# Keeping 3 MB of expert 29's gate and up rows in place of 2 MB of the last down rows, with the last five loads in halves

## The edit

`kept` now holds three quarters (chunks 5 to 7, 3 MB) of the second gate and up load of expert 29, so that load 87 of 96 brings only its first quarter. The first MB of `kept` is asked for right after the two loads of expert 0, the other two where the kept down rows were. The last down load is whole again. The last five loads come in halves, and the very last in a half and two quarters. Small buffers (`glu`, `lin`, `yr`, `pickgT`, `gT`, `fin`, `spare`) move to other places to make room. Constants: `EXPERTS` is 32, `ESLOT` 4, `QUARTERS` 4, `GU_LOADS` 2, `EXPERT_LOADS` 3, `CH` 8.

```diff
@@ -76,9 +76,11 @@
 TURNS = PAIRS // UNROLL
-KEPT = D // 2 // P
+KEPT = 3
+KEPT_EXPERT = EXPERTS - 3
 REFILL_END = 3 * ESLOT
 LOAD_TURNS = (PASS_LOADS - ESLOT - REFILL_END) // TURN_LOADS
+KEPT_LOAD = GU_LOADS + EXPERT_LOADS * (KEPT_EXPERT - 1) + 1
 BIAS_TURN = 3
@@ -238,13 +240,11 @@
         hs = take(2 * D).rearrange("p (t n) -> p t n", t=2)
-        gl = take(2 * D)
-        hT = gl.rearrange("p (c k) -> p c k", c=CH)
-        fin = gl.rearrange("p (t n) -> p t n", t=2)
-        gl = gl[:, 0:D]
+        hT = take(2 * D)
+        gl, glu, lin = hT[:, 0:D], hT[:, D:D + 512], hT[:, D + 512:2 * D]
+        hT = hT.rearrange("p (c k) -> p c k", c=CH)
         xg = take(CH * P).rearrange("p (c j) -> p c j", c=CH)
-        spare = arena[:, at[0]:at[0] + D]
-        glu, lin, sg, act = [take(512) for _ in range(4)]
+        kept = [take(2 * D)]
         gfin = take(D)
@@ -254,11 +254,15 @@
         braw = [rows[32 * n:32 * n + EXPERTS, :] for n in (1, 2)]
-        yr = take(512)
-        pickgT = take(2 * P)
-        gT = take(2 * P)[0:EXPERTS, :]
-        kept = take(KEPT * D)
+        sg, act = [take(512) for _ in range(2)]
+        tail_kept = at[0]
+        kept += [take(2 * D) for _ in range(KEPT - 1)]
         assert at[0] <= tail
+        pickgT = wr[:]
+        gT = kst[0:EXPERTS, K_LT:K_LT + 2 * P]
+        yr = kst[:, K_FM:K_FM + 512]
+        fin = more[:, 0:2 * D].rearrange("p (t n) -> p t n", t=2)
+        spare = more[:, 2 * D:3 * D]
...
@@ -497,17 +501,29 @@
+            def part_of(idx, rows, q0, q1, arrived):
+
+                part = slice(q0 * QWIDTH, q1 * QWIDTH)
+                sp.dma_start(eslot(idx)[:, part], rows[:, part]).then_inc(arrived, 16)
+
             def last_loads(base):
-                for idx in range(PASS_LOADS - ESLOT, PASS_LOADS):
-                    if idx == PASS_LOADS - ESLOT:
-                        whole_load(idx, base, 1)
-                        continue
+                for idx in range(REFILL_END + LOAD_TURNS * TURN_LOADS, PASS_LOADS):
+                    left = PASS_LOADS - 1 - idx
+                    whole = wide_loaded[idx % ESLOT]
                     slot_free(idx, base)
-                    rows = rows_of(idx - GU_LOADS, 1) if idx < PASS_LOADS - 1 else down_rows(EXPERTS - 1)
-                    parts = QUARTERS if idx < PASS_LOADS - 1 else QUARTERS // 2
-                    for q in range(parts):
-                        quarter_of(idx, rows, q, wide_loaded[idx % ESLOT] if q == parts - 1 else end_loaded[idx % ESLOT][q])
+                    rows = rows_of(idx - GU_LOADS, 1) if left else down_rows(EXPERTS - 1)
+                    if idx == KEPT_LOAD:
+                        part_of(idx, rows, 0, QUARTERS - KEPT, whole)
+                    elif left > ESLOT:
+                        part_of(idx, rows, 0, QUARTERS, whole)
+                    else:
+                        part_of(idx, rows, 0, 2, half_loaded[left])
+                        if left:
+                            part_of(idx, rows, 2, QUARTERS, whole)
+                        else:
+                            part_of(idx, rows, 2, 3, s_third)
+                            part_of(idx, rows, 3, QUARTERS, whole)
...
@@ -544,10 +558,12 @@
                 sp.dma_start(eslot(idx), gate_up_rows(0, idx)).then_inc(wide_loaded[idx], 16)
+            kept_rows = gate_up_rows(KEPT_EXPERT, 1)
+            sp.dma_start(kept[0], kept_rows[:, EWIDTH - 6 * D:EWIDTH - 4 * D]).then_inc(s_kept, 16)
             mixer_slots_free(0, 4)
...
             sp.wait_ge(s_mg, 4)
-            sp.dma_start(kept, down_rows(EXPERTS - 1)[:, EWIDTH // 2:EWIDTH]).then_inc(s_kept, 16)
+            sp.dma_start(arena[:, tail_kept:tail_kept + 4 * D], kept_rows[:, EWIDTH - 4 * D:EWIDTH]).then_inc(s_kept, 16)
             mixer_slots_free(4, 6)
...
@@ -1691,10 +1707,15 @@
                     idx = GU_LOADS + o + k
+                    w = eslot(idx)[:, 2 * j * D:2 * (j + 1) * D]
+                    if part_kept and c >= CH - KEPT:
+                        if c == CH - KEPT:
+                            pe.wait_ge(s_kept, 32)
+                        w = kept[c - (CH - KEPT)]
                     for n in range(2):
...
                             ins = mm(bank[home + n][h * CAP:(h + 1) * CAP, :], xg[:, c, e * CAP:(e + 1) * CAP],
-                                     eslot(idx)[:, (2 * j + h) * D + n * 512:(2 * j + h) * D + (n + 1) * 512],
+                                     w[:, h * D + n * 512:h * D + (n + 1) * 512],
                                      start=c == 0, stop=c == CH - 1)
@@ -1713,12 +1734,17 @@
-            def down(tb, o, x):
+            def down(tb, o, x, half=None):
                 pe.wait_ge(s_act, x + 1)
-                arrived(tb, o)
+                if half is None:
+                    arrived(tb, o)
+                else:
+                    pe.wait_ge(half, ahead[0])
                 idx = GU_LOADS + o
                 for c in range(CH):
+                    if half is not None and c == CH // 2:
+                        arrived(tb, o)
                     ins = down_chunk(c, eslot(idx)[:, c * D:(c + 1) * D], c == 0, c == CH - 1)
...
@@ -1750,7 +1776,7 @@
-                gate_up(tb, o, 1, 2, None, first_features)
+                gate_up(tb, o, 1, 2, None, first_features, ending)
                 pick_rows(x, 0)
@@ -1761,17 +1787,18 @@
                 pick_rows(x + 1, 1)
-                down(tb, o + 5, x + 1)
+                down(tb, o + 5, x + 1, half_loaded[ESLOT] if ending else None)
                 scatter(x + 1)
...
-                n = idx % ESLOT
-                parts = QUARTERS if n < ESLOT - 1 else QUARTERS // 2
-                if q < parts - 1:
-                    pe.wait_ge(end_loaded[n][q], b * 16 + 16)
-                elif q == parts - 1:
-                    pe.wait_ge(wide_loaded[n], b * (16 * PASS_USES) + 16 * PASS_USES)
+                left = PASS_LOADS - 1 - idx
+                if q == 0:
+                    pe.wait_ge(half_loaded[left], ahead[0])
+                if q == 2 and left == 0:
+                    pe.wait_ge(s_third, ahead[0])
+                if q == (3 if left == 0 else 2):
+                    pe.wait_ge(wide_loaded[idx % ESLOT], b * (16 * PASS_USES) + 16 * PASS_USES)
@@ -1779,12 +1806,10 @@
-                pe.wait_ge(wide_loaded[0], b * (16 * PASS_USES) + 16 * PASS_USES)
                 for c in range(CH):
...
                     idx = first + k
-                    if k == 1:
-                        end_quarter(idx, j, b)
+                    end_quarter(idx, j, b)
                     for n in range(2):
@@ -1807,15 +1832,14 @@
                 pick_rows(x + 1, 1, 0)
-                pe.wait_ge(s_kept, 16)
                 pe.wait_ge(s_act, x + 2)
                 idx = first + 3
-                for c in range(KEPT, CH):
-                    down_chunk(c, kept[:, (c - KEPT) * D:(c - KEPT + 1) * D], c == KEPT, False)
-                for c in range(KEPT):
+                for c in range(CH):
                     if c % 2 == 0:
                         end_quarter(idx, c // 2, b)
-                    used(down_chunk(c, eslot(idx)[:, c * D:(c + 1) * D], False, c == KEPT - 1), idx)
+                    ins = down_chunk(c, eslot(idx)[:, c * D:(c + 1) * D], c == 0, c == CH - 1)
+                    if c % 2 == 1:
+                        used(ins, idx)
                 for t in range(2):
@@ -1853,7 +1877,7 @@
                 tb = pe.snap(b * TURNS + (TURNS - 1))
-                expert_pair(tb, 0)
+                expert_pair(tb, 0, True)
                 last_pair(tb, b)
```

More of the change, by code:

```diff
@@ L295, in build @@
         part_loaded = [sem(f"first_quarters_of_slot{n}_loaded") for n in range(ESLOT)]
-        s_kept = sem("kept_down_rows_loaded")
+        s_kept = sem("kept_gate_up_rows_loaded")
         s_ahead = sem("first_half_of_last_slot_loaded")
-        end_loaded = [[sem(f"quarter{q}_of_slot{n}_loaded_for_last_expert") for q in range(QUARTERS - 1)]
-                      for n in range(ESLOT)]
+        half_loaded = [sem(f"first_half_of_load{n}_before_the_end_loaded") for n in range(ESLOT + 1)]
+        s_third = sem("third_quarter_of_last_load_loaded")
         filled = [sem(f"bank{n}_filled") for n in range(ROT)]
@@ L523, in whole_pass @@
                         whole_load(REFILL_END + o, turn, j * (2 * UNROLL) + 1)
-                for idx in range(REFILL_END + LOAD_TURNS * TURN_LOADS, PASS_LOADS - ESLOT):
-                    whole_load(idx, base, 1)
                 last_loads(base)
@@ L1681, in arrived, with gate_up @@
                     pe.wait_ge(part_loaded[idx % ESLOT], parts[0] + 48 * (idx // ESLOT))
-            def gate_up(tb, o, e, home, fresh, between):
+            def gate_up(tb, o, e, home, fresh, between, part_kept=False):
                 for c in range(CH):
@@ L1736, in _, with expert_pair @@
             ahead, parts = [None], [None]
-            def expert_pair(tb, u):
+            def expert_pair(tb, u, ending=False):
                 g = tb * UNROLL + u
```

## The program it belongs to

```python
def moe_ffn(h, w_router, b_router, w_gate_up, b_gate_up, w_down, b_down):
    N, D = h.shape                                   # D = 1024, 32 experts
    logits = (h @ w_router + b_router).astype(jnp.float32)
    top_val, top_idx = lax.top_k(logits, TOP_K)      # TOP_K = 4
    gate = jax.nn.softmax(top_val, axis=-1)
    ...
    def expert_block(args):
        tok, e, g = args
        xb = h_pad[tok]
        gu = xb @ w_gate_up[e] + b_gate_up[e]        # 1024 -> 2048
        x_glu, x_lin = gu[:, :D_EXPERT], gu[:, D_EXPERT:]
        x_glu = jnp.minimum(x_glu, SWIGLU_LIMIT)
        x_lin = jnp.clip(x_lin, -SWIGLU_LIMIT, SWIGLU_LIMIT)
        act = x_glu * jax.nn.sigmoid(SWIGLU_ALPHA * x_glu) * (x_lin + 1)
        yb = act @ w_down[e] + b_down[e]             # 1024 -> 1024
        return yb * g[:, None].astype(yb.dtype)
    ...
# h = h + moe_ffn(rms_norm(h)); the output is rms_norm(h)[:, 16:]
```

## Where the time went without the edit

| | |
|---|---|
| median of 3 executions | 1174.15 us (1173.03 to 1175.33) |
| profiled execution: time, span | 1176.58 us, 1174.8 us |
| mean granted TensorE clock | 0.985 |
| PE busy | 1109.2 us, 94% of the span |
| DVE, ACT, POOL busy | 336.3, 206.3, 14.5 us |
| queue of SyncE (q1) | 429.45 MB, 87.4% of 16 engines' span |
| HBM read, written | 432.13 MB, 1.05 MB |
| chain that ended last | PE 67%, DMA 27%, DVE 2%, ACT 2%, issue 1% |
| costliest: L1696, gate and up products | 992 x 599 ns and 992 x 597 ns |
| L1712, down products | 528 x 615 ns and 496 x 618 ns |

### One profiled run, no edit

How to read it: one execution, slowest core, us unless ns; L and a number is a source line. 1 busy time by engine, 2 the same in 40 slices (tenths; PEclk the granted TensorE clock), 3 DMA queues, 4 the chain that set the end, 5 groups by cost and what they waited for, 6 DMA issues and landing times.

```text
span 1174.8 us, 13591 instructions
## 1 busy us (share of the span) xinstructions
PE 1109.2 (94%) x5490; PEld 528.0 (45%) x5490; DVE 336.3 (29%) x773; ACT 206.3 (18%) x361; POOL 14.5 (1%) x27
## 2 busy tenths in 40 slices
PE   8999999999999999989899999898989899999897
PEld 6878888553443434333434343334333433343333
DVE  2256442131232222313222322122222222222223
ACT  2437772031001000100000100000000010100012
POOL 3010000000000000000000000000000000000000
PEclk9999999999999999999989999999999999999999
DMA  9813237759999999999999999999999999999992
GB/s 303 279 37 110 106 109 285 322 203 423 421 431 432 433 434 431 430 432 433 434 431 429 429 429 433 436 431 430 431 433 435 431 431 430 432 436 429 432 415 99
DMA packets 39734, 433.66 MB, mean 369 GB/s; under 512 B 3144, under 2 KB 19682, under 8 KB 23188
## 3 DMA queue, kind: packets, MB, share of 16 engines
q1 hardware_dynamic: 38144, 429.45, 87.4%
q0 software_dynamic: 960, 2.30, 0.6%
q10 hardware_dynamic: 596, 1.45, 0.4%
HBM read 432.13 MB, written 1.05 MB: 369 GB/s over the span
## 4 chain that ended last, share of the span: by engine, by line
PE 67%; DMA 27%; DVE 2%; ACT 2%; issue 1%; SPq 0%; ACTq 0%; DVEq 0%
PE psum L1696 24%; PE psum L1712 13%; DMA arena<-in_w_down 12%; DMA ring<-in_w_down 10%; PE psum L1550 4%; PE psum L1600 4%; PE psum L1732 3%; PE psum L1350 2%; PE psum L1529 2%; DMA ring<-in_w_gate_up 2%; DMA arena<-in_w_gate_up 2%; PE psum L1569 2%; PE psum L1673 2%; PE psum L1790 1%; ACT arena L769 1%; PE psum L1310 1%
## 5 line engine op out<-in xcount | busy, mean ns | idle before, releaser
L1696 PE MATMUL psum<-ring,arena 128*64 128x512 f32 x992 | 221.5, 599 | 3.9 <-DMA ring<-in_w_gate_up 3.9
L1696 PE MATMUL psum<-arena 128*64 128x512 f32 x992 | 220.4, 597 | 1.5 <-DMA arena<-in_w_gate_up 1.5
L1193 DVE TENSOR_TENSOR h<-h,psum 128x1024 f32<-128x1024 f32 x64 | 75.3, 1218 | 423.0 <-PE psum L1732 423.0
L1696 PEld LDWEIGHTS psum<-ring,arena 128*64 128x64 f32 x992 | 69.3, 138 | 138.8 <-issue 137.1
L1712 PE MATMUL psum<-ring,arena 128*64 128x512 f32 x528 | 121.9, 615 | 9.6 <-DMA ring<-in_w_down 7.2
L1696 PEld LDWEIGHTS psum<-arena 128*64 128x64 f32 x992 | 68.7, 137 | 135.8 <-issue 132.5
L1712 PE MATMUL psum<-arena 128*64 128x512 f32 x496 | 115.1, 618 | 11.1 <-DMA arena<-in_w_down 11.0
L1173 DVE TENSOR_TENSOR arena<-psum,biasT 128x512 f32<-128x512 f32 x64 | 44.0, 687 | 196.5 <-PE psum L1673 196.5
L759 ACT ACTIVATE arena<-arena 128x512 f32<-128x512 f32 x32 | 20.2, 630 | 413.7 <-DVE arena L1177 413.7
L1732 PE MATMUL psum<-arena 64*128 64x512 f32 x256 | 63.6, 611 | 25.2 <-ACT arena L769 25.2
L1712 PEld LDWEIGHTS psum<-ring,arena 128*64 128x64 f32 x528 | 40.3, 141 | 80.0 <-issue 80.0
(11 more groups left out here) (232 smaller groups left out, 767.9 us busy)
## 6 DMA issues: line engine op xcount, KB each, us to landing
arena<-in_w_gate_up SPq DMA_DIRECT2D x29, 4096.0 KB, 29.8
ring<-in_w_gate_up SPq DMA_DIRECT2D x28, 4096.0 KB, 29.8
arena<-in_w_down SPq DMA_DIRECT2D x14, 4096.0 KB, 29.0
ring<-in_w_down SPq DMA_DIRECT2D x13, 4096.0 KB, 27.7
arena<-in_w_gate_up SPq DMA_DIRECT2D x16, 1024.0 KB, 15.4
ring<-in_w_in SPq DMA_DIRECT2D x14, 1024.0 KB, 12.1
ring<-in_w_down SPq DMA_DIRECT2D x14, 1024.0 KB, 16.4
ring<-in_w_gate_up SPq DMA_DIRECT2D x8, 1024.0 KB, 15.4
```

The source lines that it names most:

```text
L1193: v.tensor_tensor(half, half, banks(4 + 2 * t, 6 + 2 * t), ALU.add).then_inc(s_acc[t], 1)
L1696: ins = mm(bank[home + n][h * CAP:(h + 1) * CAP, :], xg[:, c, e * CAP:(e + 1) * CAP], eslot(idx)[:, (2 * j + h) * D + n * 512:(2 * j + h) ...
```

## Expected

The prediction took the stream of expert weights to bound the kernel where the change acts. Removing three TensorE waits gave 1174.15 - 4.0 = 1170.1 us; it forecast 1170.2 us, range 1168.6 to 1172.3, with chance 0.88 of faster.

## On the chip

Run time stayed within half a per cent, down by 0.38%.

The changed kernel took 1170.03 us, median of 8 runs (1168.54 to 1170.84), against 1174.29 us for the kernel before (8 runs, 1173.03 to 1175.51) beside it. The ratio is 0.9962, with a 95% interval of 0.9951 to 0.9972: 4.5 us less, between 3.3 and 5.8.

A forecast was written before the change was run, and what follows sets the result against it.

The forecast's parts named there:

- What bounds the end: Last experts: TensorE passes each 4 MB block in about 7.0 us, the next load lands after 9.6 to 9.7 us.
- The sum: TensorE's three waits near experts 28 and 29 go: 1.66 + 2.19 + 0.17 = 4.0 us saved.
- Worth of the old kept rows: Last down load: kept rows bring nothing, as transfers end near 1150 us and the last down product starts at 1155.7.
- Halves in place of quarters, moved buffers: Last loads: halves cost nothing, since the last quarter is due near 1157 us and lands near 1148.
- The end of the transfers: End of the expert stream: transfers end 2.4 us earlier, with 2 MB (4.9 us) back in the last load.
- The third MB is paid for in idle time: After expert 0's loads: queue idle from 187.4 to 211.9 us takes the extra MB; expert stream starts as before.
- The rival that it would push the stream back: Expert 1's load: extra 1 MB delays the stream 2.4 us, waits return at halved loads, 1176.6 us; slower had chance 0.02.
- 7.3 us of lead: Loads from expert 29's second gate and up on land 7.3 us earlier, more than any lag left.

## Afterwards

### Why the prediction was right, and what it left out

The changed kernel was forecast at 1170.2 us, within 1168.6 to 1172.3, and took 1170.03. The main cause of the 4.3 us (1174.29 to 1170.03): TensorE's last waits for loads, 1.66 us before the second gate and up load of expert 29, 2.19 us before the down rows of expert 28 and 0.17 us before those of expert 29, are gone, because 3 MB were taken out of the stream just ahead of them: out of the load that ended the first wait. With 3 MB taken out only three loads later, and all else as in the changed kernel, the kernel took 1174.87 us, no less than the kernel before.

- **What bounds the end.** The prediction said that each load of 4 MB takes TensorE about 7.0 us and the stream 9.7, and that the three waits are what the loads still cost. Right. From expert 29's first product to the start of the last down product the kernel before took 85.87 us, the changed one 81.65.
- **The sum.** Predicted 1.66 + 2.19 + 0.17 = 4.0 us; this stretch gave 4.22, the other 0.2 being 0.07 us at each of the three waits: the timeline counts a wait from the modelled end of the products ahead, and without a wait the next product starts 0.07 us before that end. The medians moved by 4.3. That it fits so closely is in part luck, since the answer depends on where the stretch begins. Both profiles have a wait further ahead, for the down rows of expert 27. In the kernel before (first) the products behind it ran slower, and in the changed kernel they didn't:

```profile
1029.54 8.64 PE L1712 MATMUL psum<-ring,arena 128*64 128x512 f32 x32 [2.36 <-DMA ring<-in_w_down]
1028.57 7.09 PE L1733 MATMUL psum<-ring,arena 128*64 128x512 f32 x32 [2.35 <-DMA ring<-in_w_down]
```

  From these rows to the start of the last down product it is 126.19 and 120.56 us, a gain of 5.63; from the first expert's first product it is 903.08 and 898.67, a gain of 4.41. One execution of each kernel doesn't settle the second digit, and the interval of the ratio allows 3.3 to 5.8 us.
- **Worth of the old kept rows.** "Nothing", it said, as TensorE asks for the last down rows long after they land. Right: with no rows kept at all, 2 MB more in the stream, and all else as in the changed kernel, it took 1174.48 us against 1174.63.
- **Halves in place of quarters, moved buffers.** The halves were predicted to cost nothing, and the moved buffers were not priced. The run with no rows kept had both, and showed no difference.
- **The end of the transfers.** Predicted 2.4 us earlier, as 3 MB fewer come ahead of the last load and 2 MB more in it. Right: counted from expert 29's first product it was 80.6 us and is 78.2.
- **The third MB is paid for in idle time.** Right. From the issue of expert 0's loads to that of expert 1's first load it was 24.48 us before and 24.49 with the extra MB between them. The extra MB was moved mostly from 20 to 30 us after the first issue, where the transfer engines had been 0.61 busy and are 0.81 now, and in the 10 us after that they moved 411 GB/s, and 413 before. The rival that it would push the stream back by 2.4 us, to 1176.6 us, did not come about.
- **What it left out: how little would have done.** It said that 7.3 us of lead is more than any lag that is left, which is so, but not that 4.9 us suffice. With 2 MB of expert 29 kept the kernel took 1168.66 us (ratio 0.9953, interval 0.9939 to 0.9966), and the stretch was 81.64 us. One MB gave 1171.48 us, with 1.05 us of waiting left. So the gain by MB kept of 0, 1, 2 and 3 is 0.6 (within its interval of no change), 3.2, 5.5 and 4.5 us by the ratios, and 0.2, 3.1, 4.2 and 4.2 us in the stretch. The third MB bought nothing that can be seen.
- **What it left out: the clock behind a wait.** It priced a wait by its length alone. In the profile of the kernel with nothing kept, the products behind the last wait for a load, of 2.18 us, took 8.78 us and not 7.09, at a lower granted clock, 1.69 us on top that no later wait took back. There the removal of the wait was worth more than its length. With 3 MB taken out three loads later the same happened behind a wait of 2.04 us, but the next wait was shorter for it (0.48 us, and 2.19 before the change), so that it cost nothing. In the profile of the kernel before it didn't happen inside the stretch. How often it does in the executions that weren't profiled is not known; that this is why the 2 MB kernel's median is lower still was not tried, and its 5 runs don't tell it from the changed kernel.

The stream itself ran at 431 GB/s between 1060 and 1100 us in the kernel before and at 426 in the changed one. The Trainium skill's page "DMA: Bandwidth & Descriptors", section "Where 436 GB/s comes from", names 435 GB/s as the ceiling of the ports into on-chip memory; the trace agrees, with 429 to 436 GB/s in every slice of the kernel before from 323 to 1116 us, 29.4 us each. Shorter stretches of a profile can show more, such as 448 GB/s over 3 us at a DMA share of 1.04, which is above what there is and so a matter of how the profile spreads packets over time. By that ceiling next to no speed was left to find in the loads, only bytes and their place.

### What to carry to other kernels

Where a stream of loads and an engine run almost evenly, find the last waits for loads in the trace. In this kernel, bytes loaded ahead of time helped only if they were taken out of the stream in front of these, and only as many as closed the lag (2 MB did, 1 MB nearly). Bytes taken out behind them, as the last rows of all, ended the transfers earlier and the kernel not at all. And compare two profiles over the same stretch, from one product to another, before reading a difference of spans as the change's: here 2.3 of 6.6 us came from the part ahead of it. Try more than one beginning: moved to the wait before, it changed the gain from 4.2 to 5.6 us.

### What the runs showed of the hardware

The granted clock of TensorE can fall behind waits for loads of little more than 2 us. In the kernel with nothing kept, products that began after a wait of 2.18 us show this (stretch, length, then busy times of PE, PEld, DVE, ACT and POOL, granted clock, DMA share, GB/s):

```profile
1083.00:1086.00 3.00, 1.09 (x6) 0.20 (x2) 0.00 (x0) 1.30 (x2) 0.00 (x0) 1.00 1.04 448
1086.00:1088.00 2.00, 1.73 (x6) 0.69 (x8) 0.00 (x0) 0.00 (x0) 0.00 (x0) 0.67 0.87 377
1088.00:1095.00 7.00, 7.00 (x28) 1.93 (x24) 0.00 (x0) 0.00 (x0) 0.00 (x0) 0.85 1.02 440
1095.00:1102.00 7.00, 6.21 (x44) 4.62 (x44) 3.40 (x4) 0.60 (x1) 0.00 (x0) 1.00 0.99 421
```

The clock stood at full speed (2.4 GHz) until the wait, was at the lower level (1.2 GHz) for part of the next 9 us, which gives means of 0.67 and 0.85, and came back while TensorE was busy. The Trainium skill's page "TensorE: Matmul & The Clock Gate", section "HAM oscillation — how this bites in real kernels", describes waits for loads between bursts of products that bring the clock down. The trace agrees that they do, though the waits on that page are longer than these; by the measurement, some of 2.04 to 2.36 us are enough. It doesn't happen each time. In the changed kernel five waits of 2.18 to 2.36 us between 795 and 1029 us were followed by products of 7.09 us, and in the kernel before, after a wait of 2.19 us at the same place in the stream, the clock stayed at 1.00:

```profile
1089.00:1091.00 2.00, 1.72 (x8) 0.63 (x10) 0.00 (x0) 0.00 (x0) 0.00 (x0) 1.00 0.80 344
```

Further ahead, where the next waits absorb it, the same drop costs nothing. Between 737 and 1039 us the kernel before has it six times (products of 8.64 to 8.79 us at a granted clock of 0.81 or 0.82) and the changed kernel once; these are two of the six:

```profile
737.98 8.79 PE L1712 MATMUL psum<-arena 128*64 128x512 f32 x32 [2.18 <-DMA arena<-in_w_down]
796.38 8.78 PE L1712 MATMUL psum<-ring,arena 128*64 128x512 f32 x32 [2.35 <-DMA ring<-in_w_down]
```

The changed kernel's products ran at full speed behind the same wait as in the second of these rows, and it has a wait of 1.52 us more before the next one that both have. The kernel before has no wait for a load between 796.38 and 854.59 us, as the slower products have taken that time. The changed kernel:

```profile
795.48 7.09 PE L1733 MATMUL psum<-ring,arena 128*64 128x512 f32 x32 [2.35 <-DMA ring<-in_w_down]
844.02 7.09 PE L1717 MATMUL psum<-ring,arena 128*64 128x512 f32 x32 [1.52 <-DMA ring<-in_w_gate_up]
853.65 7.09 PE L1733 MATMUL psum<-arena 128*64 128x512 f32 x32 [2.18 <-DMA arena<-in_w_down]
```

From the first of these rows to the last it is 58.17 us, and 58.21 in the kernel before (854.59 - 796.38): the loads set the pace there. From the first expert's first product to expert 29's first, it is 1069.86 - 252.65 = 817.2 us before and 1067.48 - 250.46 = 817.0 after, and in the profiles of the other four kernels 815.2 to 817.7 us. What makes these 2.5 us is not known, and it is another reason not to read the last microsecond of a difference from one profile of each.
